# Broadcast factors by transposes, sums of squares through PSUM, wider head factors and an earlier reciprocal in a two-block transformer kernel

### What does this kernel compute?

```python
def rms_norm(x, g):
    y = x * lax.rsqrt(jnp.mean(x * x, axis=-1, keepdims=True) + EPS)
    return y * g

# first block, each layer
h = rms_norm(x, g_mix[l]); proj = h @ w_in[l]
...
e = jnp.exp(s - m); den = jnp.sum(e, axis=-1, keepdims=True); p = e / den    # dilated attention
...
h = rms_norm(x, g_ffn[l]); x = x + (silu(h @ w1[l]) * (h @ w3[l])) @ w2[l]

# second block, each layer
q = _axial_rope(_rms_norm(q.reshape(b, s, N_Q_HEADS, HEAD_DIM), q_gain[l]), row_ang, col_ang)
k = _axial_rope(_rms_norm(k.reshape(b, s, N_KV_HEADS, HEAD_DIM), k_gain[l]), row_ang, col_ang)
```

### Which lines change?

`spread` uses `transpose` (data passed through, one pass) where it used a float32 `matmul` with the identity. `q_spread` transposes a 128 x 512 tile that VectorE has filled ahead (`wide`, or `rdens`, which is free then), 4 transposes in place of 8 matmuls, and waits for that tile. The first chunk's squares and their running sum lie in PSUM bank 7; at the start they are added chunk by chunk, too. TensorE's matmuls on constants go from 18 to 32. VectorE takes the reciprocals of a dilated block in the step of the block's last head, ahead of that step's mask and maximum.

```diff
-        WARM = 18
+        WARM = 32
...
             def spread(vals, col, bank):
                 for blk in range(NQB):
-                    last = nc.tensor.matmul(ps[bank][:, blk * P:(blk + 1) * P],
-                                            vals[:, col + blk:col + blk + 1].to_broadcast([P, P]), ident,
-                                            start=True, stop=True)
+                    last = nc.tensor.transpose(ps[bank][:, blk * P:(blk + 1) * P],
+                                               vals[:, col + blk:col + blk + 1].to_broadcast([P, P]), ident)
...
-                pe.wait_ge(rs_ready, rs_n.next())
-
                 def q_spread(t):
+                    pe.wait_ge(wide_ready, 5 * lay + t + 1)
                     for blk in range(NQB):
-                        for e in range(2):
-                            col = 10 * blk + 2 * t + e
-                            last = nc.tensor.matmul(ps[2 + t % 2][HD * e:HD * e + HD, blk * P:(blk + 1) * P],
-                                                    rs[:, col:col + 1].to_broadcast([P, HD]), ident,
-                                                    start=True, stop=True)
+                        two = slice(blk * P, (blk + 1) * P)
+                        last = nc.tensor.transpose(ps[2 + t % 2][:, two], (wide, rdens)[t % 2][:, two], ident)
                     last.then_inc(qb_done, 1)
...
             def squared(c):
-                nc.scalar.activation(s32[:, c, :], x[:, c, :], ACT.Square).then_inc(sq_ready, 1)
+                to = ps[7][:] if c == 0 else s32[:, c, :]
+                nc.scalar.activation(to, x[:, c, :], ACT.Square).then_inc(sq_ready, 1)
...
             def square(c):
                 dve.wait_ge(sq_ready, sq_n.next())
                 if c > 0:
-                    to = sq_sum[:] if c == DC - 1 else s32[:, 0, :]
-                    added = nc.vector.tensor_tensor(to, s32[:, 0, :], s32[:, c, :], ALU.add)
+                    to = sq_sum[:] if c == DC - 1 else ps[7][:]
+                    added = nc.vector.tensor_tensor(to, ps[7][:], s32[:, c, :], ALU.add)
...
-                    last = i if group == 4 else i - 1
...
-                    if not divided and 0 <= last < n and last % n_heads == n_heads - 1:
-                        dve.wait_ge(p_ready, p_0 + last + 1)
-                        nc.vector.reciprocal(rden[:, 0:n_heads], den[:, last // n_heads % 2, 0:n_heads]).then_inc(rden_ready, 1)
+                    if not divided and i < n and i % n_heads == n_heads - 1:
+                        dve.wait_ge(p_ready, p_0 + i + 1)
+                        nc.vector.reciprocal(rden[:, 0:n_heads], den[:, i // n_heads % 2, 0:n_heads]).then_inc(rden_ready, 1)
...
-            dve.wait_ge(sq_ready, sq_n.next(DC))
-            nc.vector.tensor_reduce(sq_sum[:], s32[:].rearrange("p c t -> p t c"), AX_X, ALU.add).then_inc(sum_ready, 1)
+            for c in range(DC):
+                square(c)
...
+                def widened(t):
+                    to = (wide, rdens)[t % 2][:].rearrange("p (b e c) -> p b e c", b=NQB, e=2)
+                    each = rs[:].rearrange("p (b k) -> p b k", k=10)[:, :, 2 * t:2 * t + 2].unsqueeze(3)
+                    nc.vector.tensor_copy(to, each.to_broadcast([P, NQB, 2, HD])).then_inc(wide_ready, 1)
+                for t in range(2):
+                    widened(t)
...
                         nc.vector.tensor_tensor(qk2[:, t, :], ps[2 + t % 2][:], qk2[:, t, :], ALU.mult).then_inc(fin_done, 1)
+                        if t < 3:
+                            widened(t + 2)
```

More of the change, by code:

```diff
@@ L237, in build @@
         rden = own("rden", [P, 8])
+        wide = own("wide", [P, T])
         one = own("one", [P, 1])
@@ L338, in build @@
         qb_done = sem("qb_done")
+        wide_ready = sem("wide_ready")
         ch_done = sem("ch_done")
@@ L2138, in _ @@
                 nc.vector.tensor_scalar(var[:, 0:40], nt[:, 0:40], 1.0 / HD, EPS, ALU.mult, ALU.add).then_inc(var_ready, 1)
-                roots(40)
+                roots(40, signal=False)
                 dve.wait_ge(post_done, post_n.next())
                 nc.vector.tensor_copy(v2[:], ps[7][:].rearrange("p (c e) -> p c e", e=P)).then_inc(fin_done, 1)
+                def widened(t):
[4 more added lines that the diff above has]
+                    widened(t)
                 def q_rest(t):
```

### What did one profiled run look like?

How to read it: one execution, slowest core, us unless ns; L and a number is a source line. 1 busy time by engine, 2 the same in 40 slices (tenths; PEclk the granted TensorE clock), 3 DMA queues, 4 the chain that set the end, 5 groups by cost and what they waited for, 6 DMA issues and landing times.

```text
span 2481.1 us, 38182 instructions
## 1 busy us (share of the span) xinstructions
PE 2437.9 (98%) x12563; PEld 1965.7 (79%) x12563; DVE 1089.3 (44%) x1741; ACT 683.4 (28%) x1330; POOL 1821.2 (73%) x2371
## 2 busy tenths in 40 slices
PE   9999999999999999999999999999999999999998
PEld 7776777888888888877687888888888887778876
DVE  5657553224312124647735223421213717573475
ACT  4445232112201013526315111210102414323251
POOL 6688667878777778768766777877878666657654
PEclk9999999999999999999999999999999899989999
DMA  4233312232333323223421322223332222112201
GB/s 156 85 120 112 135 60 83 92 96 93 94 101 93 102 91 97 93 94 112 161 85 46 92 98 95 94 96 99 93 101 96 71 91 71 35 45 91 80 35 68
DMA packets 65525, 226.57 MB, mean 91 GB/s; under 512 B 7552, under 2 KB 14208, under 8 KB 64896
## 3 DMA queue, kind: packets, MB, share of 16 engines
q1 hardware_dynamic: 63824, 221.19, 27.7%
q10 hardware_dynamic: 1584, 3.86, 0.4%
HBM read 222.93 MB, written 2.10 MB: 91 GB/s over the span
## 4 chain that ended last, share of the span: by engine, by line
PE 42%; POOL 29%; issue 21%; DMA 2%; DVE 2%; POOLq 2%; ACT 1%; SPq 0%; DVEq 0%; ACTq 0%
PE ps L644 12%; PE ps L645 12%; PE ps L646 12%; POOL wlo L508 10%; POOL whi L506 8%; POOL raw L534 3%; POOL pool_tick L505 3%; POOL ada_acc L536 3%; DMA raw<-w_abc 2%; POOL prob L550 2%; PE ps L805 1%; PE ps L770 1%; POOLq L507 1%; PE ps L1239 1%; PE ps L698 1%
## 5 line engine op out<-in xcount | busy, mean ns | idle before, releaser
L508 POOL TENSOR_TENSOR wlo<-raw,whi 128x512 fp32r<-128x512 f32 (+1 forms) x700 | 935.1, 1336 | 55.9
L644 PE MATMUL ps<-h,whi 128*128 128x512 f32 (+1 forms) x1952 | 767.0, 393 | 9.2 <-POOL wlo L508 3.8
L646 PE MATMUL ps<-h,wlo 128*128 128x512 f32 (+1 forms) x1952 | 760.8, 390 | 0.0
L645 PE MATMUL ps<-h,whi 128*128 128x512 f32 (+1 forms) x1952 | 760.3, 390 | 0.0
L505 POOL TENSOR_TENSOR pool_tick<-one 128x1 f32<-128x1 f32 x700 | 158.1, 226 | 486.4 <-PE ps L646 422.5
L644 PEld LDWEIGHTS ps<-h,whi 128*128 128x128 f32 (+1 forms) x1952 | 366.0, 187 | 89.2 <-issue 6.6
L506 POOL CAST whi<-raw 128x512 fp32r<-128x512 f32 (+1 forms) x700 | 436.6, 624 | 0.0
L646 PEld LDWEIGHTS ps<-h,wlo 128*128 128x128 f32 (+1 forms) x1952 | 365.8, 187 | 78.2
L645 PEld LDWEIGHTS ps<-h,whi 128*128 128x128 f32 (+1 forms) x1952 | 366.1, 188 | 75.5
L644 PE MATMUL ps<-y,whi 128*128 128x512 f32 x608 | 238.1, 392 | 0.2
L646 PE MATMUL ps<-y,wlo 128*128 128x512 f32 x608 | 236.6, 389 | 0.0
(11 more groups left out here) (337 smaller groups left out, 3268.8 us busy)
## 6 DMA issues: line engine op xcount, KB each, us to landing
raw<-w SPq DMA_DIRECT2D x120, 512.0 KB, 3.5
raw<-w_abc SPq DMA_DIRECT2D x68, 512.0 KB, 3.5
raw<-w_ada SPq DMA_DIRECT2D x48, 512.0 KB, 3.6
raw<-w_gate SPq DMA_DIRECT2D x48, 512.0 KB, 3.5
raw<-w_in SPq DMA_DIRECT2D x44, 512.0 KB, 3.5
raw<-w_pac SPq DMA_DIRECT2D x16, 512.0 KB, 3.6
raw<-w_o SPq DMA_DIRECT2D x16, 512.0 KB, 3.5
raw<-w_out SPq DMA_DIRECT2D x16, 512.0 KB, 3.5
```

What stands on the lines that cost most here:

```text
L508: pool.tensor_tensor(wlo[:, s, r], raw[:, s, r], whi[:, s, r].bitcast(F32), ALU.subtract).then_inc(made, 1)
L644: nc.tensor.matmul(out, whi[:, s, w], moving[:, c, :], start=(c == 0), stop=False)
L645: nc.tensor.matmul(out, whi[:, s, w], rest[:, c, :], start=False, stop=False)
L646: last = nc.tensor.matmul(out, wlo[:, s, w], moving[:, c, :], start=False, stop=(c == n - 1))
```

### How long did it take before?

| | |
|---|---|
| time, median of 3 | 2480.94 us (2480.67 to 2481.07) |
| the profiled execution, its own time | 2482.86 us |
| its span in the trace | 2481.1 us |
| mean granted TensorE clock | 0.991 |
| busy: TensorE, VectorE, ScalarE, GpSimd | 2437.9, 1089.3, 683.4, 1821.2 us |
| chain that ended last | TensorE 42%, GpSimd 29%, issue 21% |

### Faster or slower?

New time over old: 0.9932, so faster.

The kernel takes 2464.77 us (median of six runs, 2463.05 to 2466.41) against 2481.11 us of the kernel before on the same chip (2480.67 to 2484.28): a ratio of 0.9932, 95% interval 0.992 to 0.9945, so 16.3 us less, between 14 and 20 us by the interval. The profiled execution has a span of 2464.6 us, 16.5 us less than the one of before.

A forecast was written before the change was run, and what follows sets the result against it. TensorE, busy for 98% of the span, was taken as the limit. Gains of 7.5 + 4.5 + 2.3 + 1 = 15.3 us, less 1.3 us for other waits, gave 2467 us, range 2461.5 to 2473.5 us.

The forecast's parts named there:

- TensorE's stream sets the time: Whole kernel: TensorE, busy for 98% of the span, is the limit, so shortening its stream shortens the kernel.
- Head factors: Ten `q_spread` calls, 1.09 us each, become four transposes of 0.45 us a call: about 4.5 us gained.
- The new wait for the wide tiles costs nothing: Before each `q_spread`: VectorE fills the wide tiles in its idle time, so waiting for them should cost nothing.
- Token factors: 15 `spread` calls, 1.34 us each, become four transposes: 0.4 to 0.7 us gained a call, about 7.5 us.
- Start: 32 constant matmuls keep the clock up, second unit gains 1 us, earlier square sums remove a 1.15 us wait: about 2.3 us.
- Dilated attention: TensorE's 2.8 us of waits for reciprocals in seven places go, but later mask and maximum leave 1 us gained.
- the way to the other side: 14 more constant matmuls delay the first unit about 4 us; delayed maxima and wide-tile waits eat 15 us: some 2486 us.
- What the forecast feared, the mask and maximum: Dilated attention: mask and maximum, behind the earlier reciprocals, come up to 0.85 us later.
- Adds of squares off the path: Both blocks: the cheaper adds of squares gain nothing, since no TensorE wait ends on them there.
- 1.3 us taken off for gains that end in other waits: Whole kernel: 1.3 us subtracted from the 15.3 us sum because some gains end in other waits.

### Why the prediction held in its total and not in its terms

The main cause of the 16.3 us is that TensorE, busy for 98% of the span, has fewer and shorter groups of matmuls between its weight units: with the head factors alone turned into transposes of a widened tile the kernel took 2473.31 us (7.8 us less), with the token factors alone turned into transposes 2475.38 us (5.7 us less), together 13.5 us. The time, 2464.77 us, lies within the forecast range of 2461.5 to 2473.5 us and 2.2 us under the forecast 2467. The terms were these.

- **TensorE's stream sets the time.** Right. Its busy time fell by 14.8 us, the span by 16.5, and the four parts of the change add up (15.6 us one by one, 16.3 together).
- **Head factors (the spreading of a factor for each token and head, ten calls), forecast 0.45 us a call and 4.5 us.** The mechanism was right, the size was not, and this is the term that was mis-sized most: 0.76 us a call in the traces, 7.8 us when this part was made alone. The step that failed was to subtract busy times (1.09 and 0.6 us). A group's busy time ends with its last record, and that end lies beside work of the next unit: after the change 0.25 us of the 0.60, before only 0.06 of the 1.09. What counts is how long the next unit's first matmul is kept away: 1.34 us before and 0.58 us after, from the start of one unit's last matmul to the start of the next unit's first. With float32 matmuls on the widened tile it was 1.04 us: 0.30 us of the gain came from the whole columns and 0.46 from the transpose.
- **The new wait for the wide tiles costs nothing.** Right: after the change TensorE's row for these transposes shows no idle time.
- **Token factors (the spreading of a factor for each token, 15 calls), forecast 7.5 us.** Probably too large: 5.7 us alone, with an interval of 3.0 to 7.7 that just takes the forecast in. The six single calls of the first block gave 0.45 us each in the traces (from 1.03 to 0.58 us between the neighbours' starts). The four that stand in two pairs gave 0.96 us a pair, and TensorE lost it again some ten microseconds later, at a tile of VectorE that the shorter spreads did not make come earlier. What the five of the second block gave cannot be told apart from what the granted clock did, which makes the stage of the norms between the layers 23.2 to 26.3 us long in kernels with the old spread.
- **Start, forecast 2.3 us.** Right: 1.8 to 2.9 us in the traces, 2.3 on average (the third unit began at 24.90 to 25.96 us in five traces with the old start and at 23.10 and 23.14 with the new one), and 2.6 us alone with an interval of 0 to 4.7. The clock stayed up (early matmuls 0.39 us instead of 0.63), and the sum of squares came at 20.2 us. The second unit was held by its weights until 17.21 us instead of the forecast 16.74, since their transfer landed later: GpSimd's wait for it ended at 14.90 us, in the trace of before at 14.05. With the constant matmuls alone the third unit began at 24.48 us, so they do not do it by themselves. The 4 us by which the way to the other side had them hold back the first unit were 0.2 (10.75 us against 10.54).
- **Dilated attention, forecast 1 us.** The size was right in the trace, 1.0 us over the two stages, and too small to be measured by the time: with the early reciprocals alone the kernel took 2481.6 against 2481.09 us. The wait for the reciprocals fell from 2.8 to 0.7 us, nearly as forecast, but TensorE then waited 2.0 instead of 0.3 us for the queries' tile of the next stage. What the forecast feared, the mask and maximum, was not it: VectorE came to a copy ahead of that tile earlier, while GpSimd still added, and the copy took 4.37 us instead of 2.29.
- **Adds of squares off the path.** Right: from 0.68 to 1.79 us each they went down to 0.68 to 0.70, and the lead over the kernel before did not grow over the stages that hold them.
- **1.3 us taken off for gains that end in other waits.** Too little: the two pairs of token factors alone gave back 1.9 us, a loss that their 5.7 us already hold. The head factors made up for it with 3.3 us more than forecast. That the total came out nearer than its terms is luck.

### What carries over to other kernels?

On an engine with a full stream, price a small group of matmuls by the distance between the starts of its neighbours, not by its busy time, which ends beside work of the next group. A factor that only has to be copied across partitions was cheaper here by a transpose of a broadcast operand than by a float32 matmul with the identity (0.35 against 0.81 us for four blocks of 128 columns), and two half-width columns were better made one whole tile on an engine that sits idle (0.30 us a call). A wait that is shortened inside a stage is worth only what the next wait downstream does not take back: look for the tile that the following stage needs, and for the work of another engine that an earlier start runs into.

### What did the runs show of the hardware that was not expected?

- A float32 matmul with the identity is two records in the trace, a transpose one. Records of half the columns were not half the price: 0.064 us each with 64 stationary columns (1.03 us for 16), 0.10 us with 128 (0.81 us for 8), and 0.088 us for a transpose of 128. The Trainium skill, TensorE: Matmul & The Clock Gate, section "Part 4: PE-mode transpose", gives about 275 ns for a 128 x 128 transpose of bf16 data in one kernel's context. The records of the float32 transposes here are about as long (272 ns), but four in a row hold the stream for only 0.35 us.
- A copy on VectorE that begins while GpSimd still adds took 4.37 to 4.38 us, four times out of four, and ended 2.15 us after the add had; begun 0.5 us after the add's end it took 2.28 to 2.29 us, twelve times out of twelve.
- The start of the kernel before varies more than its one trace shows. In the kernel that spreads the head factors by float32 matmuls on the widened tile and has the same start, TensorE waited 2.14 us for the sum of squares; then the granted clock fell within the third unit (0.83 from 25 to 35 us, 1.00 in the trace of before), and its matmuls went from 0.39 to 0.63 us, which cost another 1.5 us. The new start has no such wait. That fits the start's part giving 2.6 us by the medians and 1.8 us against the one trace of before, which has the earliest of five old starts.
